# Dilated sample attention in three sub-slots between feed-forward items instead of two

## The chip, the cores and the metric

One Trainium2 chip, all 8 of its cores, one launch. Each core works on its own share of the two prompt sequences (2,048 own positions and 2,048 halo positions before them) and on 16 of the 128 samples (8 new positions each, 128 rows together). No core waits for another. The metric is the device time of the slowest core, in microseconds (us).

## What is computed

One decoder layer for a prompt group and a sample group that share all weights. What touches the change is the dilated attention (B) of the samples, against a cache of 2,048 rows:

```python
DIL_GROUPS = ((128, 1), (512, 4), (2048, 16))
def gather_attn(q, k_all, v_all, dilation, steps):
    idx = (n_past + jnp.arange(t))[:, None] - dilation * jnp.arange(steps + 1)[None, :]
    kg = jnp.take(k_all, idx, axis=1)
    vg = jnp.take(v_all, idx, axis=1)
    sc = jnp.einsum('ntkgd,ntjkd->ntkgj', q, kg) * ATTN_SCALE
    lse = jax.nn.logsumexp(sc, axis=-1)
    p = jnp.exp(sc - lse[..., None])
    o = jnp.einsum('ntkgj,ntjkd->ntkgd', p, vg)
```

Around it: a half-step SwiGLU FFN (`x + 0.5 * ((silu(u @ w_gate) * (u @ w_up)) @ w_down)`), the combined input projection, sliding-window attention (A) with sinks, the gated merge, cross-attention to a memory, and a second half-step FFN.

## The kernel before, in words

The kernel is written by hand for the five engines. `plan` makes one list of steps; each engine's function walks that list in order and emits its own part of each step, and semaphores join the engines. So an engine's instruction order is the order of the steps, and an engine that waits holds up everything of its own that stands behind. TensorE carries the large matmuls; ScalarE (ACT) and VectorE (DVE) empty PSUM and do the softmax; GpSimd (POOL) issues the loads of the cache and does small scalar work; SyncE (SP) issues weight loads and stores.

The first FFN runs over eight blocks of four 128-row tiles. For a block there are 22 items `gu` (L1481: 16 matmuls for gate and up, then tanh on ScalarE at L1706 and two operations on VectorE at L1849 and L1853), then, after the projection of the block before (`qj`, `tq`), six items `dn` (L1502, three parts for each half of the columns, PSUM banks held for four tiles; emptied at L1863). After nearly every item stands a sub-slot with other work. In blocks 1 to 5 this is the prompt's attention; once that is done, from item 12 of block 6 until the end of block 7, it is the attention of the samples (`sample_slot` L678, which calls `slot_sample` L1000). Into the same places the pre-norms are put: `na` (square and sum on ScalarE, L1693, then two small ones on GpSimd, L2037 and L2038), `nb` (VectorE, L1835) and `nc` (8 transposes on TensorE, L1478, copied out of PSUM by VectorE at L1841 for even norms and by ScalarE at L1698 for odd ones). They stand ahead of the sub-slot's own work.

The dilated attention of the samples has 16 units, one for each sample, numbered 0 to 15 here. A unit is

- `kt` 0, 1, 2 (L2178): transposes of the cached keys in three groups, 8, 8 and 4, each into one PSUM bank (L2186), copied out by VectorE (L2362) or ScalarE (L2300) in turn, into one of two key buffers;
- `bs` 0, 1, 2 (L2190): the scores of each group, a mask matmul (L2201) and two more (L2203), and the own keys (L2206, L2208). `bs` p waits for the copy of `kt` p (`self.read(e, s.kt.fill)`);
- `S`: the maxima on VectorE (L2370, L2371), then three exponentials on ScalarE (L2310);
- `T`: 11 transposes of the probabilities (L2244, waiting for all three exponentials), copied by ScalarE (L2337) and VectorE (L2397);
- `V`: 11 matmuls with the cached values (L2255), copied by ScalarE (L2344).

Sliding-window attention of the samples has eight units of its own, worked by `slot_a` (L971): `T` of one (a part of L2244), `V` of the one before it (L2265), and for every second one the key transposes `ka` (L2175, copied by ScalarE at L2293) and the scores `S` (L2220, L2221), which wait for that copy.

What goes into one sub-slot is set by `slot_sample`: `slot_b` (L909, `V` of the unit before, all of `kt`, `bs` and `S`), then `slot_bT` (L962), then `slot_a`; for each third unit `slot_bT` and `slot_a` share a sub-slot, so that three units take eight sub-slots. What is left when block 7 ends is emitted in one piece by `samples_close` (L1013). PSUM banks are given out by `Plan.take` (L58), the longest unused first, leaving out the held ones.

Of the kernel before, what the change touches and what calls it, by code (L numbers as in the profile page):

```python
# [111 lines left out]
class Kernel:  # L112
# [757 lines left out]
    def samples_open(self):  # L870

        self.sgs, self.sbs, self.skt = [], [], []
        self.last_own = self.seq[-1]
        self.step("msk")
        for i in range(4):
            g = Rec()
            g.i, g.kt, g.units = i, None, []
            self.sgs.append(g)
        for s in range(16):
            u = Rec()  # L880
            u.kind, u.s, u.T, u.V, u.ktf = "b", s, None, None, []
            self.sbs.append(u)
        self.plan_qs(self.sbs[0])
        self.plan_bl(0)
        self.plan_al(0)
        self.plan_al(0, True)
        self.plan_bl(0, True)
        self.plan_bl(1)
        self.sample_rest, self.sb_late = 3, False
        self.sa_todo = [(g, h) for g in self.sgs for h in range(2)]  # L890
        self.sb_at = 0
        self.sa_T = self.sa_V = self.sb_T = self.sb_V = None
# [11 lines left out]
        s.oab = [16 * ((self.pl.count.get("oab", 0) + 1 - x) // 2) for x in range(2)]  # L904

    def samples_left(self):
        return bool(self.sa_todo or self.sb_at < 16 or self.sa_T or self.sa_V or self.sb_T or self.sb_V)

    def slot_b(self):  # L909

        if self.sb_V:
            u = self.sb_V
            self.step("V").u = u
            u.V = self.pl.take()
            u.vd = self.pl.nth("v")
            self.sb_V = None
            if u.s < 15:
                self.plan_bl(u.s + 1, True)
        if self.sb_at < 16:
            u = self.sbs[self.sb_at]  # L920
            self.sb_at += 1
            u.S = []
            self.plan_kt(u, 0)
            self.plan_kt(u, 1)
            self.plan_bs(u, 0)
            self.plan_kt(u, 2)
            self.plan_bs(u, 1)
            self.plan_bs(u, 2)
            u.mx = [self.pl.nth("mx") for _ in range(4)]
            u.old = self.sbs[u.s - 1] if u.s else None  # L930
            self.step("S").u = u
            for f in u.S:
                self.pl.drop(f)
            if u.s < 14:
                self.plan_bl(u.s + 2)
            self.sb_T = u
# [63 lines left out]
    def slot_sample(self):  # L1000
        if self.sb_T:
            self.slot_bT()
            if self.sb_at % 3 == 0:
                self.slot_a()
                self.sb_late = False
        elif self.sb_late:
            self.slot_a()
            self.sb_late = False
        else:
            self.slot_b()  # L1010
            self.sb_late = True

    def samples_close(self):  # L1013
        while self.samples_left():
# [2100 lines left out]
```

How the kernel before makes its waits and increments, by code:

```python
    def wait_ge(self, e, sem, value):  # L1435
        if self.met.get(id(sem), 0) < value:
            self.met[id(sem)] = value
            e.wait_ge(sem, value)
# [1 line left out]
    def on(self, ins, sem, value, when=True):  # L1441
        if when and self.met.get(id(sem), 0) < value:
            self.met[id(sem)] = value
            ins._wait_ge(sem, value)
        return ins
# [1 line left out]
    def filled(self, e, f):  # L1448
        self.wait_ge(e, self.full[f.i], f.k)
# [1 line left out]
    def read(self, e, f):  # L1451
        self.wait_ge(e, self.free[f.i], f.fr)
# [1 line left out]
    def empty(self, e, f):  # L1454
        if f.before:
            self.wait_ge(e, self.free[f.i], f.before)
# [1 line left out]
    def wjob(self, e, j):  # L1458
        self.wait_ge(e, (self.s_w if j.first else self.s_wr)[j.slot], j.ready)
# [3 lines left out]
    def pe(self, e):  # L1463
        self.met = {}
        do = {"nc": self.pe_nc, "gu": self.pe_gu, "gh": self.pe_gh, "dn": self.pe_dn, "qj": self.pe_qj, "tq": self.pe_tq, "S": self.pe_S, "T": self.pe_T,
              "V": self.pe_V, "ga": self.pe_ga, "br": self.pe_br, "rows": self.pe_rows, "mq": self.pe_mq, "mk": self.pe_mk, "ot": self.pe_ot,
              "mt": self.pe_mt, "ka": self.pe_ka, "kt": self.pe_kt, "bs": self.pe_bs, "ck": self.pe_ck}
        self.wait_ge(e, self.s_c[0], 16)
        for s in self.steps:
            if s.kind in do:
                do[s.kind](e, s)
# [1 line left out]
    def pe_nc(self, e, s):  # L1473
        n = s.n
        u, f = self.u[n.i % 2], n.tr
        self.wait_ge(e, self.s_u, n.i + 1)
        for k in range(8):
```

## Time and profile before

| | |
|---|---|
| median of 3 runs | 2549.57 us (2547.65 to 2682.84) |
| the profiled execution | 2544.91 us |
| its slowest core (core 0), first to last instruction | 2543.1 us |
| the other seven cores | 2498.8 to 2528.0 us |
| TensorE busy on core 0 | 2296.4 us (90%) |
| the stretch with the samples' attention on core 0 | 1177 to 1512 us |

The profile is one execution, taken on core 0. A row of a timeline has its start, its duration, the engine, the line, the operation, the tiles and how many instructions are merged; in square brackets how long the engine had been idle before it and what it had waited for. The duration of matmuls overlaps with the next row by some tenths.

### The profile page before, as it was taken

Reading aid. Unit: us, or ns where it says so; the run is one execution under the profiler, and the core shown is the slowest. Engines: PE = TensorE matmul, PEld = TensorE weight load, DVE = VectorE, ACT = ScalarE, POOL = GpSimd, SP = SyncE. Lnnn points to the kernel's source line nnn. Section 1 sums busy time; section 2 is a strip of 40 time slices with the busy share of each in tenths; the row PEclk is TensorE's granted clock in tenths of the full one; section 3 lists DMA queues with packets and bytes.
Section 4 is the critical chain, followed back from the end, with each engine's and each line's share of the span. In section 5 each row is a group of like instructions: output and inputs, shape, how many; then the busy total and the mean of one; then the engine's idle time right before and its main releaser. Section 6 shows DMA issues by size and latency. Waiting matters only on the chain.

```text
span 2543.1 us, 39039 instructions; the slowest of 8 cores (2498.8 to 2543.1 us)
## 1 busy us (share of the span) xinstructions
PE 2296.4 (90%) x13976; PEld 1151.5 (45%) x13976; DVE 1205.6 (47%) x2452; ACT 858.5 (34%) x2151; POOL 300.5 (12%) x622
## 2 busy tenths in 40 slices
PE   5989889999899899998999998788999889898997
PEld 2544334454444354444445444434444344344553
DVE  3432144455455455454455334554753743845442
ACT  3211122344344344354434435515132132133211
POOL 2100111001001001004234320101001001000101
PEclk8999989999999999999999999989999999999999
DMA  8998989768878878737766766543657747643432
GB/s 205 148 165 168 193 213 195 212 177 186 228 183 183 216 177 194 214 98 182 179 152 151 183 198 201 189 153 131 220 157 179 253 141 200 240 150 129 169 126 99
DMA packets 126781, 453.69 MB, mean 178 GB/s; under 512 B 21632, under 2 KB 51072, under 8 KB 95872
## 3 DMA queue, kind: packets, MB, share of 16 engines
q1 hardware_dynamic: 97568, 366.96, 44.8%
q0 software_dynamic: 29024, 84.25, 23.3%
q8 instruction: 114, 1.87, 0.3%
q14 instruction: 75, 0.61, 0.1%
HBM read 478.69 MB, written 102.31 MB: 228 GB/s over the span
## 4 chain that ended last, share of the span: by engine, by line
PE 67%; DMA 12%; DVE 7%; ACT 6%; issue 4%; POOL 2%; SPq 1%; POOLq 0%; ACTq 0%; DVEq 0%
PE ps L1491 26%; PE ps L1509 18%; PE ps L2653 3%; PE ps L1525 3%; DMA o_kv<-arena 3%; PE ps L2611 2%; ACT arena L1794 2%; DMA arena<-wl_in 2%; PE ps L1478 2%; DMA arena<-w_gu 2%; PE ps L2631 1%; PE ps L1498 1%; DVE arena L1835 1%; PE ps L2666 1%; PE ps L1621 1%
## 5 line engine op out<-in xcount | busy, mean ns | idle before, releaser
L1491 PE MATMUL ps<-arena 128*128 128x512 bf16 x4224 | 972.5, 387 | 26.2 <-DMA arena<-w_gu 9.4
L1491 PEld LDWEIGHTS ps<-arena 128*128 128x128 bf16 x4224 | 410.9, 100 | 515.3 <-issue 73.8
L1509 PE MATMUL ps<-arena 128*128 128x512 bf16 x2200 | 488.4, 381 | 6.6 <-DMA arena<-wl_d 6.5
L1849 DVE SCALAR_TENSOR_TENSOR arena<-arena,ps 128x512 f32<-128x512 f32 x264 | 181.3, 687 | 405.7 <-ACT arena L1706 405.6
L1509 PEld LDWEIGHTS ps<-arena 128*128 128x128 bf16 x2200 | 212.8, 98 | 261.6 <-issue 17.1
L1706 ACT ACTIVATE arena<-ps 128x512 f32<-128x512 f32 x264 | 158.1, 599 | 468.0 <-PE ps L1491 467.3
L1794 ACT ACTIVATE arena<-ps,arena 128x256 bf16<-128x256 f32 x384 | 176.8, 477 | 191.8 <-DVE arena L1951 191.8
L1835 DVE SCALAR_TENSOR_TENSOR arena<-arena 128x1024 bf16<-128x1024 f32 (+1 forms) x136 | 173.6, 1280 | 140.3 <-POOL arena L2038 132.7
L1853 DVE TENSOR_TENSOR arena<-ps,arena 128x512 bf16<-128x512 f32 x264 | 182.2, 690 | 68.3 <-PE ps L1491 64.3
L1693 ACT ACTIVATE arena<-arena 128x1024 bf16<-128x1024 f32 x136 | 143.3, 1055 | 210.5 <-PE ps L1478 46.8
L2037 POOL TENSOR_SCALAR arena<-arena 128x1 f32<-128x1 f32 x136 | 49.8, 366 | 1383.7 <-ACT arena L1693 1369.8
L1525 PE MATMUL ps<-arena 128*128 128x512 bf16 (+1 forms) x680 | 167.5, 397 | 11.3 <-DMA arena<-wl_in 11.3
L1951 DVE TENSOR_REDUCE arena<-ps 128x2 f32<-128x512 f32 x192 | 122.8, 683 | 47.2 <-PE ps L1608 33.2
L1478 PE MATMUL ps<-arena 128*128 128x128 bf16 x952 | 76.0, 228 | 53.4 <-DVE arena L1835 43.1
L1863 DVE SCALAR_TENSOR_TENSOR arena<-ps,arena 128x512 f32<-128x512 f32 x95 | 64.9, 690 | 119.2 <-PE ps L1509 119.0
L1698 ACT ACTIVATE arena<-ps 128x1024 bf16<-128x1024 bf16 x59 | 60.4, 1025 | 163.6 <-PE ps L1478 163.6
L2611 PE MATMUL ps<-arena 128*128 128x512 bf16 x384 | 97.0, 406 | 10.0 <-DMA arena<-wl_gate 8.0
L1525 PEld LDWEIGHTS ps<-arena 128*128 128x128 bf16 x680 | 66.3, 102 | 84.1 <-issue 24.9
L1478 PEld LDWEIGHTS ps<-arena 128*128 128x128 bf16 x952 | 63.8, 102 | 78.6 <-issue 61.0
L2653 PE MATMUL ps<-arena 128*128 128x512 bf16 x408 | 89.8, 379 | 1.6 <-DMA arena<-wl_out 1.1
L1841 DVE COPY arena<-ps 128x1024 bf16<-128x1024 bf16 x60 | 41.1, 686 | 104.6 <-PE ps L1478 104.6
L1794 ACT ACTIVATION_READ_ACCUMULATOR arena<-ps,arena 128x1 f32 x384 | 80.3, 209 | 0.0
(205 smaller groups left out, 2149.8 us busy)
## 6 DMA issues: line engine op xcount, KB each, us to landing
arena<-wscr SPq DMA_DIRECT2D x69, 1024.0 KB, 7.3
arena<-wl_d SPq DMA_DIRECT2D x48, 1024.0 KB, 6.2
arena<-wl_gu SPq DMA_DIRECT2D x44, 1024.0 KB, 6.2
arena<-wl_d SPq DMA_DIRECT2D x24, 768.0 KB, 6.5
arena<-wl_in SPq DMA_DIRECT2D x16, 1024.0 KB, 15.9
arena<-wl_gate SPq DMA_DIRECT2D x16, 1024.0 KB, 6.6
arena<-hs SPq DMA_DIRECT2D x30, 512.0 KB, 10.7
wscr<-arena SPq DMA_DIRECT2D x12, 1024.0 KB, 16.8
```

The source lines that it names most:

```text
L1478: ins = self.on(e.transpose(out=self.psb(f)[:, k * 128:(k + 1) * 128], in_=u[:, k * 128:(k + 1) * 128], identity=self.identb), self.free[f ...
L1491: ins = self.on(e.matmul(self.ps[f.i][:, 0:512], lhsT=wv[:, w, k, col], rhs=s.b.uTx[:, k, 0:512], start=(k == 0), stop=(k == 7)), self.fre ...
L1509: ins = self.on(e.matmul(self.ps[f.i][:, :], lhsT=s.b.hT[:, s.f0 + k, x * 128:(x + 1) * 128], rhs=wv[:, k, :], start=(s.part == 0 and k == ...
L1525: ins = e.matmul(self.ps[f.i][:, 0:nw], lhsT=self.uTm[:, k, n.col:n.col + 128], rhs=wv[:, k, :], start=(k == 0), stop=(k == 7))
L1693: e.activation(out=self.u[n.i % 2] if n.junk is None else n.junk, in_=self.x[n.t.slot], func=AF.Square, accum_out=self.ss[:, n.i % 8:n.i % ...
L1706: self.on(e.activation(out=t[:, 0:512], in_=self.ps[s.g.i][:, :], func=AF.Tanh, scale=0.5), self.full[s.g.i], s.g.k).then_inc(self.free[s. ...
L1794: ins = e.activation(out=P[:, h * 256:(h + 1) * 256], in_=self.ps[f.i][:, (h % 2) * 256:(h % 2) * 256 + 256], func=AF.Exp, bias=ost[:, k, ...
L1835: self.on(e.scalar_tensor_tensor(out=self.x[n.t.slot] if n.gain == GFINAL else self.u[n.i % 2], in0=self.x[n.t.slot], scalar=self.rs[:, n. ...
L1849: self.on(e.scalar_tensor_tensor(out=t[:, 0:512], in0=t[:, 0:512], scalar=1.0, in1=self.ps[g.i][:, :], op0=ALU.add, op1=ALU.mult), self.fr ...
L1853: self.on(e.tensor_tensor(out=s.b.hT[:, s.f, 0:512], in0=self.ps[u.i][:, :], in1=t[:, 0:512], op=ALU.mult), self.free[g.i], g.fr).then_inc ...
L2611: ins = e.matmul(self.ps[f.i][:, :], lhsT=wv[:, s.w, k, col], rhs=b.uTp[:, k, 0:512], start=(k == 0), stop=(k == 7))
L2653: ins = self.on(e.matmul(self.ps[f.i][:, :], lhsT=act[:, k, x * 128:(x + 1) * 128], rhs=wv[:, k, :], start=(k == 0), stop=(k == s.kc - 1)) ...
```

## The change

`slot_b` now ends after the transposes of two key groups. The scores, the third key group and `S` move to a new `slot_bS`, which runs in the next sub-slot. `slot_bT` and `slot_a` then always share a sub-slot. For each third unit `slot_b` and `slot_bS` share one, so that three units still take eight sub-slots. Where a unit has nothing left, `slot_a` may run alone.

```diff
@@ samples_open
-        self.sample_rest, self.sb_late = 3, False
+        self.sample_rest, self.sb_S = 3, None
@@ samples_left
-        return bool(self.sa_todo or self.sb_at < 16 or self.sa_T or self.sa_V or self.sb_T or self.sb_V)
+        return bool(self.sa_todo or self.sb_at < 16 or self.sa_T or self.sa_V or self.sb_T or self.sb_V or self.sb_S)
@@ slot_b
             u.S = []
             self.plan_kt(u, 0)
             self.plan_kt(u, 1)
+            self.sb_S = u
+
+    def slot_bS(self):
+        if self.sb_S:
+            u = self.sb_S
+            self.sb_S = None
             self.plan_bs(u, 0)
             self.plan_kt(u, 2)
             self.plan_bs(u, 1)
@@ slot_sample
         if self.sb_T:
             self.slot_bT()
-            if self.sb_at % 3 == 0:
-                self.slot_a()
-                self.sb_late = False
-        elif self.sb_late:
             self.slot_a()
-            self.sb_late = False
+        elif self.sb_S:
+            self.slot_bS()
         else:
             self.slot_b()
-            self.sb_late = True
+            if self.sb_at % 3 == 0:
+                self.slot_bS()
+            if not self.sb_S and not self.sb_T:
+                self.slot_a()
```

The lines behind L925 move down by 3 to 6: L2186 of before is L2192 in the changed kernel, L2201 is L2207, L2203 is L2209, L1491 is L1497, L1478 is L1484, L1509 is L1515.

TensorE at unit 1, items 15 and 16 of block 6, before. L1491 are the items' matmuls, L1478 a norm's transposes, L2255 the values of unit 0, L2186 key transposes, L2201 and L2203 scores:

```order
L1491 MATMUL ps<-arena 128x512 x16
L1478 MATMUL ps<-arena 128x128 x8
L2255 MATMUL ps<-arena 128x256 x11
L2186 MATMUL ps<-arena 128x128 x16
L2201 MATMUL ps<-arena 128x512
L2203 MATMUL ps<-arena 128x512 x2
L2186 MATMUL ps<-arena 128x128 x4
L2201 MATMUL ps<-arena 128x512
L2203 MATMUL ps<-arena 128x512 x2
```

The same place in the changed kernel:

```order
L1497 MATMUL ps<-arena 128x512 x16
L1484 MATMUL ps<-arena 128x128 x8
L2261 MATMUL ps<-arena 128x256 x11
L2192 MATMUL ps<-arena 128x128 x16
L1497 MATMUL ps<-arena 128x512 x16
L2207 MATMUL ps<-arena 128x512
L2209 MATMUL ps<-arena 128x512 x2
L2192 MATMUL ps<-arena 128x128 x4
L2207 MATMUL ps<-arena 128x512
L2209 MATMUL ps<-arena 128x512 x2
```

An item's 16 matmuls now stand between the key transposes and the first scores.

TensorE at the third `ka`, after an item `dn` (L1509, L1515) of block 6, before (L2244 probability transposes of attention A, L2265 its values, L2175 its key transposes, L2220 and L2221 its scores):

```order
L1478 MATMUL ps<-arena 128x128 x8
L2244 MATMUL ps<-arena 128x128 x5
L2265 MATMUL ps<-arena 128x64 x5
L2175 MATMUL ps<-arena 128x128 x4
L2220 MATMUL ps<-arena 128x512
```

And in the changed kernel:

```order
L1484 MATMUL ps<-arena 128x128 x8
L2250 MATMUL ps<-arena 128x128 x16
L2271 MATMUL ps<-arena 128x64 x5
L2181 MATMUL ps<-arena 128x128 x4
L2226 MATMUL ps<-arena 128x512
```

The 11 transposes of the dilated unit have moved in front of the 5 of attention A, and with them, on ScalarE, their copy of 1,024 columns ahead of that of `ka`.

TensorE at the end of block 7, unit 15, before (L2588 is the first gate projection):

```order
L1509 MATMUL ps<-arena 128x512 x32
L1478 MATMUL ps<-arena 128x128 x8
L2244 MATMUL ps<-arena 128x128 x11
L1509 MATMUL ps<-arena 128x512 x24
L1478 MATMUL ps<-arena 128x128 x8
L2255 MATMUL ps<-arena 128x256 x11
L2588 MATMUL ps<-arena 128x512 x32
```

And in the changed kernel:

```order
L1515 MATMUL ps<-arena 128x512 x24
L1484 MATMUL ps<-arena 128x128 x8
L2250 MATMUL ps<-arena 128x128 x11
L2261 MATMUL ps<-arena 128x256 x11
L2594 MATMUL ps<-arena 128x512 x32
```

The last unit's transposes and values, with an item `dn` between them before, stand back to back.

## Rows read from the trace of the kernel before

**Rows 1.** The page of the profile: its head and TensorE's share.
```profile
span 2543.1 us, 39039 instructions; the slowest of 8 cores (2498.8 to 2543.1 us)
PE 2296.4 (90%) x13976; PEld 1151.5 (45%) x13976; DVE 1205.6 (47%) x2452; ACT 858.5 (34%) x2151; POOL 300.5 (12%) x622
```

**Rows 2.** Waits of TensorE, 1170 to 1512 us: total us, times, longest.
```profile
PE ps L2201 <- ACT arena L2300: 13.8, 12, 2.1
PE ps L2201 <- DVE arena L2362: 5.6, 7, 1.5
PE ps L2220 <- ACT arena L2293: 5.0, 4, 2.1
```

**Rows 3.** Timeline of TensorE at unit 1, item 15 of block 6.
```profile
1200.67 0.38 PE L2201 MATMUL ps<-arena 128*128 128x512 bf16 x1 [2.08 <-ACT arena L2300]
...
1203.52 4.54 PE L1491 MATMUL ps<-arena 128*128 128x512 bf16 x16
```

**Rows 4.** Timeline of ScalarE at the same place.
```profile
1196.53 1.02 ACT L1698 ACTIVATE arena<-ps 128x1024 bf16<-128x1024 bf16 x1 [1.28 <-PE ps L1478]
1197.45 1.05 ACT L1693 ACTIVATE arena<-arena 128x1024 bf16<-128x1024 f32 x1
...
1198.49 0.88 ACT L2344 ACTIVATE arena<-ps 32x64 f32<-32x64 f32 x4
...
1199.39 1.02 ACT L2300 ACTIVATE arena<-ps 128x1024 bf16<-128x1024 bf16 x1
```

**Rows 5.** Timeline of TensorE at unit 3, item 20, with no norm.
```profile
1237.39 0.38 PE L2201 MATMUL ps<-arena 128*128 128x512 bf16 x1 [1.29 <-ACT arena L2300]
...
1239.31 0.27 PE L2201 MATMUL ps<-arena 128*128 128x256 bf16 x1 [0.24 <-ACT arena L2300]
...
1239.80 3.62 PE L1491 MATMUL ps<-arena 128*128 128x512 bf16 x16
```

**Rows 6.** Timeline of TensorE: first scores of units 2 and 14.
```profile
1220.53 0.38 PE L2201 MATMUL ps<-arena 128*128 128x512 bf16 x1 [1.16 <-DVE arena L2362]
...
1473.26 0.38 PE L2201 MATMUL ps<-arena 128*128 128x512 bf16 x1 [0.54 <-DVE arena L2362]
```

**Rows 7.** Timeline of VectorE and ScalarE, units 0 and 1.
```profile
1181.16 0.42 DVE L2362 COPY arena<-ps 128x512 bf16<-128x512 bf16 x1 [2.15 <-PE ps L2186]
1181.50 1.74 DVE L2370 TENSOR_REDUCE arena<-ps 128x1 f32<-128x512 f32 x3
...
1183.53 0.69 ACT L2310 ACTIVATE arena<-ps,arena 128x512 bf16<-128x512 f32 x1 [3.34 <-DVE arena L2371]
...
1186.78 0.69 DVE L1853 TENSOR_TENSOR arena<-ps,arena 128x512 bf16<-128x512 f32 x1
...
1208.77 1.27 DVE L1835 SCALAR_TENSOR_TENSOR arena<-arena 128x1024 bf16<-128x1024 f32 x1
```

**Rows 8.** Timeline of TensorE: first and third `ka`, and the item behind.
```profile
1191.47 0.38 PE L2220 MATMUL ps<-arena 128*128 128x512 bf16 x1 [0.78 <-ACT arena L2293]
...
1289.51 0.38 PE L2220 MATMUL ps<-arena 128*128 128x512 bf16 x1 [2.08 <-ACT arena L2293]
...
1290.46 8.77 PE L1509 MATMUL ps<-arena 128*128 128x512 bf16 x32
```

**Rows 9.** Timeline of TensorE: item behind unit 7's scores, and unit 15.
```profile
1346.91 4.52 PE L1491 MATMUL ps<-arena 128*128 128x512 bf16 x16
...
1493.32 0.38 PE L2201 MATMUL ps<-arena 128*128 128x512 bf16 x1 [2.08 <-ACT arena L2300]
...
1495.62 7.07 PE L1509 MATMUL ps<-arena 128*128 128x512 bf16 x32
```

**Rows 10.** Timeline at the end of block 7: ScalarE's copy, TensorE's values.
```profile
1503.62 1.02 ACT L2337 ACTIVATE arena<-ps 128x1024 bf16<-128x1024 bf16 x1 [4.95 <-PE ps L2244]
...
1509.21 1.36 PE L2255 MATMUL ps<-arena 128*128 128x256 bf16 x11
```

**Rows 11.** Waits of TensorE, 1510 to 2543 us, for gate weights.
```profile
PE ps L2611 <- DMA arena<-wl_gate: 8.0, 2, 4.2
```

## The prediction

> **What bounds the kernel now.** I read the page's head first: TensorE is busy 2296.4 of 2543.1 us, no other engine half the time [rows 1]. So the kernel is as long as TensorE's work and its waits, and a sub-slot costs what TensorE does in it plus what it waits there. The change moves no work to another engine and adds none, and three units still take eight sub-slots; so only waits can change. Then the waits of TensorE in the stretch of the samples' attention: the first matmul of a group of scores, L2201, waits 13.8 us in all for ScalarE's copies of the transposed keys and 5.6 us for VectorE's, 19.4 together. L2220, the scores of attention A, waits 5.0 us for its own key copy [rows 2]. That is all the change can get at, 1% of the span.
>
> The timeline shows why they wait. In unit 1 the scores wait 2.08 us [rows 3]. On ScalarE there stand ahead of the key copy a norm's copy of 1.02, a norm's square of 1.05 and the value copies of 0.88; the key copy itself takes 1.02 [rows 4]. Without a norm, unit 3 waits 1.29, and 0.24 once more for the third group [rows 5].
>
> **The change, part by part.** I write T for the end of an item's matmuls, and count from it; all numbers are us.
>
> *Waits removed.* The copies of groups 0 and 1 now lie beside a whole item of 16 matmuls, 3.62 [rows 5], so the first score wait goes in the units that get three sub-slots: 0, 1, 3, 4, 6, 7, 9, 10, 12, 13 and 15. Units 2, 5, 8, 11 and 14 still have keys and scores in one sub-slot and keep theirs: five waits, from 1.16 to 0.54, of 5.94 in sum [rows 6]. Four waits of 0.24 for the third group make 0.96 [rows 5]. So removed: 19.4 - 5.94 - 0.96 = 12.5.
>
> *The third group's copy.* It still stands between `bs` 0 and `bs` 2, but now right behind an item, so VectorE's last operation on the item, 0.69, and a norm may stand ahead of it. TensorE comes to `bs` 2 at about T+2.0 behind a norm's transposes (0.45, then 0.65, 0.22 and 0.65 for the groups before). Where ScalarE copies (units 1, 3, 7, 9, 13, 15) it is free: 0.24 each as in [rows 5], of which three were there before, +0.7. Where VectorE copies behind a norm's copy (units 0 and 6), it ends that at T+1.5 and its own 0.42 [rows 7] at 2.1: +0.2 each. In unit 4 the 1.27 of a `nb` [rows 7] stands there too: 0.8 + 0.69 + 1.27 + 0.15 + 0.42 = T+3.35, a wait of 1.4. Units 10 and 12 have no norm: nothing. Together +2.5. Bounds: 0.7 (only the 0.24s), and 12.5 if each of the six units with a norm in that sub-slot waited the dearest copy wait seen, 2.08.
>
> *`ka` behind the dilated transposes.* ScalarE's copy of the probabilities, 1.02 [rows 10], now stands ahead of the `ka` copy in all four `ka` sub-slots; before it did in one. First `ka`: the copy begins 0.64 after the transposes, takes 1.02, then 0.60 and 0.15 of hand-over: scores 2.4 after, TensorE has 0.9 of work; wait 1.5 for 0.78 [rows 8], +0.7. Third: behind an odd norm's copy and a square (as in [rows 4]), and `ka` takes the very bank that the probabilities leave; scores at about T+5.0, work 1.8: wait 3.2 for 2.08 [rows 8], +1.1. Fourth: +0.3. Sum +2.1; bounds 0 and, at 2.08 for each of three, 6.
>
> *A bank.* Behind the first `dn` of block 6, where four banks are held, the scores of attention A take a bank that unit 3's transposes have just filled. ScalarE empties it 1.7 after they start, TensorE is there after 1.05: +0.7; bounds 0 and 1.0 (a whole copy).
>
> *`T` waits for the exponentials.* Their chain is the maxima (1.74 for three, [rows 7]) and then about 2.0 of exponentials; in unit 0 it ended 3.2 behind the last score matmul, and the item lasts 3.5. The margin is 0.25, and a norm on VectorE (units 0, 1, 6, 7) delays the maxima by some 0.3 to 0.5: +0.2 each, +0.8; bounds 0 and 5 (four times a whole `nb`).
>
> *The end.* Unit 15 comes one sub-slot later, so its `T` and `V` stand back to back. A norm's odd copy, 1.02 as in [rows 4], and then the copy of the probabilities, 1.02 [rows 10], put `V` at T+2.8; TensorE is there at T+1.05. Nothing can fill it: +1.75, and the first gate projection is later by that. Before, `V` of 1.36 came with no wait [rows 10]. Bounds 1.0 and 2.1.
>
> *The clock.* Behind the 2.08 wait of unit 1 the next item takes 4.54 in place of 3.62, and the scores before it 2.85 in place of 2.41 [rows 3, 5]; behind that of unit 7 the item takes 4.52 [rows 9]. The granted clock is at its lower level, 1.2 of 2.4 GHz, for a part of these. Behind the 2.08 at the third `ka` the item's 32 matmuls take 8.77 [rows 8], but behind the same wait in unit 15 they take 7.07 [rows 9], so a wait of this size is followed by it three times in four. Units 1 and 7 lose their waits, and with it 0.92 + 0.90 + twice 0.44 = 2.7. I take it whole. Bounds: -2.7, and +5, if the three new waits over 1.4 (unit 4, first `ka`, end) each bring the 1.7 that the third `ka`'s brought (8.77 - 7.07). The Trainium skill ("TensorE: Matmul & The Clock Gate", A second HAM failure mode: psum-queue depth-cycling) states that short idle spells between groups of matmuls are enough to send the clock to half rate and back. By that rule the changed kernel, which keeps shorter waits and gets new ones, has as many slow spells: no 2.7, and the sum would be 2.7 higher. The rows agree in that waits of 2 us can do it; those of 1.5 and less in this stretch were not followed by slow matmuls, which is why I don't go by it.
>
> Sum: -12.5 + 2.5 + 2.1 + 0.7 + 0.8 + 1.75 = -4.6, with the clock -7.3. Behind the stretch the two kernels have the same steps in the same order, so the rest is only shifted. Against the profiled execution: 2544.9 - 7.3 = 2537.6. That execution lies 4.7 below the median of 2549.6, so for the median 2549.6 - 7.3 = 2542.3.
>
> **Rivals.** *A, the gain is given back later.* Behind the stretch TensorE waits 8.0 us for gate weights [rows 11]. If these land when the DMA engines have them and not when TensorE frees a slot, a start 7.3 earlier only waits longer: 2549.6. Against: SyncE issues them when TensorE has finished with the slot, so they move along; a part may stay.
>
> *B, the norms eat it.* The third group's copy stands behind a norm in six units. If each waits 2.08, the sum is -12.5 + 12.5 + 2.1 + 0.7 + 0.8 + 1.75 = +5.4, with no clock returned: 2555. It decides where the waits of `bs` 2 exceed 2.5 + 4.6 = 7.1. For it: norms made the waits of 2.08. Against: they did so on ScalarE, which in these sub-slots mostly carries the norm but not the copy, or the other way round.
>
> *C, the new waits don't come.* Only the first term, 0.7 of the third group, 1.0 of the end and the clock: -12.5 + 0.7 + 1.0 - 2.7 = -13.5, 2536. For it: each new wait is reckoned from durations and hand-overs to some tenths. Against: the end's wait has nothing to cover it.
>
> *D, that the change doesn't do what it says:* the scores wait on in the eleven units, since the copies are held up behind the next item's tanh. The order excludes this, as the copies stand ahead of it; I give it no time of its own.
>
> **How the numbers follow.** Forecast 0.66; A 0.15; B 0.12; C 0.07. Its own range is 2537 to 2547: about 5 to each side, from the bounds of bank, `T` and clock. Medians of the same kernel also lie some 2 us apart. The range of 8 in 10 takes in A and nearly C and B: 2534 to 2555. Of no case does the time lie 51 us away: 2%, about what a measurement of this kernel can tell from no change. Faster by more than that 0.01, within it 0.98, slower 0.01.
>
> **What would show it.** In the profile of the changed kernel: L2207's waits fall from 19.4 to about 9.5 (5.9 of first waits, 3.4 of third-group ones), with a single long one in unit 4; L2226's rise from 5.0 to about 7; L2261 gets a wait of 1.7 at the end, L2250 some tenths; item matmuls of 4.5 no longer stand behind units 1 and 7; the stretch from the first key transposes to the first gate projection is about 7 shorter. Wrong would be: L2207's waits at 15 or more (B), a stretch 7 shorter and a span that isn't (A), or slow item matmuls at new places, which takes the clock's 2.7 back.

## The result, and the profile after

Over 20 runs of each, the changed kernel's median is 2536.57 us, the kernel before's 2548.39; the ratio is 0.9957, with a 95% interval of 0.9941 to 0.9973. That is 11.0 us faster (6.9 to 15.0), 0.4%, and the interval excludes no change. The ratio leaves out the executions in which a die ran at a lower granted clock and took longer. The forecast was 7.3 us. The median of 2536.57 lies 5.7 below the forecast 2542.3, 0.4 below the forecast's own range of 2537 to 2547, and inside its range of 8 in 10, 2534 to 2555. It stands where rival C had put it (2536), so the time alone does not tell the forecast from C; the waits below do.

The profiled execution took 2547.65 us, its slowest core is now core 6. The spans of the cores differ by up to 50 us, and they do so before the change's first instruction: the first key transposes start at 1137.7 to 1177.3 us in the trace of before and at 1142.3 to 1182.6 in the one after. So spans can't be compared core by core. What can is the stretch from the first key transposes to the first gate projection, read on all eight cores: 329.7 to 333.3 us before, mean 331.5; 321.2 to 325.6 after, mean 323.0. It is 8.6 us shorter.

The page after; TensorE works as long as before and is as busy [rows 1]:

```profile
span 2545.8 us, 39045 instructions; the slowest of 8 cores (2495.5 to 2545.8 us)
...
PE 2298.0 (90%) x13976; PEld 1152.5 (45%) x13976; DVE 1204.9 (47%) x2452; ACT 857.8 (34%) x2151; POOL 295.5 (12%) x622
```

TensorE's waits on core 6, 1150 to 1520 us (line, what it waited for, total us, times, longest), which answer to [rows 2]:

```profile
PE ps L2207 <- DVE arena L2368: 5.8, 4, 2.5
PE ps L2207 <- ACT arena L2306: 4.5, 9, 1.4
PE ps L2226 <- ACT arena L2299: 4.3, 4, 1.3
...
PE ps L2261 <- ACT arena L2343: 1.7, 1, 1.7
PE ps L2181 <- ACT arena L2343: 1.6, 1, 1.6
PE ps L2226 <- ACT arena L2343: 0.5, 1, 0.5
PE ps L2271 <- ACT arena L1704: 0.3, 1, 0.3
```

The scores (L2207) waited 19.4 us on core 0 and wait 10.3 here. The waits around `ka` (L2226, L2181, L2271) were 5.0 and are 6.7, now in part for the copy of the probabilities (L2343). The last values (L2261) have a wait that was not there.

Unit 1 on core 0, where the scores waited 2.08 us and the next item took 4.54 [rows 3]:

```profile
1175.47 1.06 PE L2192 MATMUL ps<-arena 128*128 128x128 bf16 x16
1176.36 3.62 PE L1497 MATMUL ps<-arena 128*128 128x512 bf16 x16
1179.81 0.38 PE L2207 MATMUL ps<-arena 128*128 128x512 bf16 x1
...
1181.73 0.27 PE L2207 MATMUL ps<-arena 128*128 128x256 bf16 x1 [0.24 <-ACT arena L2306]
...
1182.22 3.62 PE L1497 MATMUL ps<-arena 128*128 128x512 bf16 x16
```

The item stands over the copies, the scores start at once, and the item behind runs at full clock. Unit 4 has the third group's wait behind a norm's copy and a `nb` on VectorE, and at the end `T` and `V` stand back to back; VectorE and TensorE in unit 4, then TensorE at the end, core 0:

```profile
1250.45 0.68 DVE L1847 COPY arena<-ps 128x1024 bf16<-128x1024 bf16 x1
1251.05 1.28 DVE L1841 SCALAR_TENSOR_TENSOR arena<-arena 128x1024 bf16<-128x1024 f32 x1
1252.24 0.42 DVE L2368 COPY arena<-ps 128x512 bf16<-128x512 bf16 x1
...
1252.91 0.27 PE L2207 MATMUL ps<-arena 128*128 128x256 bf16 x1 [1.14 <-DVE arena L2368]
```

```profile
1474.15 0.78 PE L2250 MATMUL ps<-arena 128*128 128x128 bf16 x11
1476.65 1.36 PE L2261 MATMUL ps<-arena 128*128 128x256 bf16 x11 [1.72 <-ACT arena L2343]
```

Behind the stretch nothing is given back. On core 0 TensorE's waits for gate weights were 8.0 us [rows 11] and are 7.8; as a mean over the cores they went from 8.4 to 7.9, and the time from the first gate projection to the last instruction is 1030.9 us before and 1031.4 after. Core 0 of the changed kernel, 1478 to 2510 us:

```profile
PE ps L2617 <- DMA arena<-wl_gate: 7.8, 2, 4.4
```

### The profile page after: what moved, and what is told of

It reads as the page before. It is cut to its first block, busy times and chain, and to the rows that moved or that the text cites. A ratio compares the mean times of both kernels' runs of the same rounds, so it can differ in the third digit from the quotient of the medians.

```text
span 2545.8 us, 39045 instructions; the slowest of 8 cores (2495.5 to 2545.8 us)
## 1 busy us (share of the span) xinstructions
PE 2298.0 (90%) x13976; PEld 1152.5 (45%) x13976; DVE 1204.9 (47%) x2452; ACT 857.8 (34%) x2151; POOL 295.5 (12%) x622
## 4 chain that ended last, share of the span: by engine, by line
PE 69%; DMA 12%; DVE 7%; ACT 5%; issue 4%; POOL 2%; SPq 1%; POOLq 0%; ACTq 0%; DVEq 0%
PE ps L1497 27%; PE ps L1515 18%; PE ps L1531 4%; PE ps L2659 3%; DMA o_kv<-arena 3%; PE ps L2617 2%; ACT arena L1800 2%; PE ps L1484 2%; DMA arena<-w_gu 2%; PE ps L2637 2%; PE ps L1504 1%; DVE arena L1841 1%; DMA arena<-wscr 1%; PE ps L2672 1%; PE ps L1627 1%
## 5 line engine op out<-in xcount | busy, mean ns | idle before, releaser
L1497 PE MATMUL ps<-arena 128*128 128x512 bf16 x4224 | 973.2, 387 | 30.2 <-DMA arena<-w_gu 12.4
L1497 PEld LDWEIGHTS ps<-arena 128*128 128x128 bf16 x4224 | 410.5, 100 | 519.6 <-issue 80.0
L1515 PE MATMUL ps<-arena 128*128 128x512 bf16 x2200 | 490.3, 382 | 4.9 <-DMA arena<-wl_d 4.9
L1855 DVE SCALAR_TENSOR_TENSOR arena<-arena,ps 128x512 f32<-128x512 f32 x264 | 181.2, 687 | 415.7 <-ACT arena L1712 415.5
L1515 PEld LDWEIGHTS ps<-arena 128*128 128x128 bf16 x2200 | 213.3, 98 | 260.9 <-issue 17.5
L1712 ACT ACTIVATE arena<-ps 128x512 f32<-128x512 f32 x264 | 158.0, 599 | 466.5 <-PE ps L1497 465.8
L1841 DVE SCALAR_TENSOR_TENSOR arena<-arena 128x1024 bf16<-128x1024 f32 (+1 forms) x136 | 173.6, 1280 | 137.0 <-POOL arena L2044 128.0
L1859 DVE TENSOR_TENSOR arena<-ps,arena 128x512 bf16<-128x512 f32 x264 | 182.2, 690 | 69.5 <-PE ps L1497 66.1
L1484 PE MATMUL ps<-arena 128*128 128x128 bf16 x952 | 75.7, 227 | 53.9 <-DVE arena L1841 43.7
L1704 ACT ACTIVATE arena<-ps 128x1024 bf16<-128x1024 bf16 x59 | 60.4, 1024 | 159.9 <-PE ps L1484 159.8
L1484 PEld LDWEIGHTS ps<-arena 128*128 128x128 bf16 x952 | 63.7, 101 | 79.3 <-issue 62.0
L2044 POOL TENSOR_TENSOR arena<-arena 128x1 f32<-128x1 f32 x136 | 79.0, 581 | 11.5
```

The costliest lines, as they stand in the source:

```text
L1484: ins = self.on(e.transpose(out=self.psb(f)[:, k * 128:(k + 1) * 128], in_=u[:, k * 128:(k + 1) * 128], identity=self.identb), self.free[f ...
L1497: ins = self.on(e.matmul(self.ps[f.i][:, 0:512], lhsT=wv[:, w, k, col], rhs=s.b.uTx[:, k, 0:512], start=(k == 0), stop=(k == 7)), self.fre ...
L1515: ins = self.on(e.matmul(self.ps[f.i][:, :], lhsT=s.b.hT[:, s.f0 + k, x * 128:(x + 1) * 128], rhs=wv[:, k, :], start=(s.part == 0 and k == ...
L1712: self.on(e.activation(out=t[:, 0:512], in_=self.ps[s.g.i][:, :], func=AF.Tanh, scale=0.5), self.full[s.g.i], s.g.k).then_inc(self.free[s. ...
L1841: self.on(e.scalar_tensor_tensor(out=self.x[n.t.slot] if n.gain == GFINAL else self.u[n.i % 2], in0=self.x[n.t.slot], scalar=self.rs[:, n. ...
L1855: self.on(e.scalar_tensor_tensor(out=t[:, 0:512], in0=t[:, 0:512], scalar=1.0, in1=self.ps[g.i][:, :], op0=ALU.add, op1=ALU.mult), self.fr ...
```

## The experiments

Each was read on all eight cores of one profiled execution. The stretch is the mean over the cores; "waits" are all of TensorE's waits in it, behind the first key transposes, by the view of waits, as a mean over the cores (without a few of some 0.2 us for which the view names no releaser); "rest" is the difference. "Low clock" is how long the granted clock was at its lower level, 1.2 of 2.4 GHz, within the stretch, from the trace's record of the clock. Two kernels were profiled a second time. All numbers are us.

| kernel | stretch | waits | rest | low clock |
|---|---|---|---|---|
| before | 331.5 | 29.4 | 302.1 | 8.0 |
| before, second profile | 331.9 | 29.1 | 302.8 | 9.6 |
| changed | 323.0 | 21.8 | 301.1 | 7.1 |
| changed, second profile | 323.4 | 21.9 | 301.5 | 8.1 |
| join_only | 337.1 | 31.9 | 305.2 | 13.7 |
| split_1_7 | 335.2 | 29.9 | 305.3 | 14.4 |
| split_others | 326.6 | 23.8 | 302.9 | 10.0 |
| ka_first | 317.8 | 18.1 | 299.8 | 3.4 |
| keys_early | 317.1 | 16.9 | 300.2 | 6.4 |
| end_joined | 324.9 | 22.1 | 302.9 | 10.8 |
| both | 312.6 | 13.1 | 299.5 | 4.8 |
| both_end | 311.9 | 12.1 | 299.8 | 5.7 |

The rest moves with the clock. An estimate from the table: at the lower level work takes twice as long, so half of the low-clock time is lost. The rest less that half is about 297 to 298.3 us in all twelve profiles, while the rest itself runs from 299.5 to 305.3.

**Is it the split? join_only.** The scores go back to the keys' sub-slot in every unit; the grouping of `T` and attention A stays.

```diff
+SPLIT = ()
     def slot_sample(self):
-        if self.sb_T:
+        if self.sb_pad:
+            self.sb_pad = False
+        elif self.sb_T:
...
             if self.sb_at % 3 == 0:
                 self.slot_bS()
+            elif self.sb_S and self.sb_S.s not in SPLIT:
+                self.slot_bS()
+                self.sb_pad = True
```

> The changed kernel with every unit's scores put back into the sub-slot of its key transposes; the sub-slot behind them stays empty, T and attention A still share one. Measured by the stretch from the first key transposes to the first gate projection, mean of the eight cores (331.5 us before, 323.0 changed). Theory (the key copies' waits and the slow clock behind them are the gain, the joining costs some): the first scores' waits are back at 19 to 21 us, the waits around ka and the last values stay at 6 to 7 and 1.7, slow item matmuls stand again behind units 1 and 7, stretch 323.0 + 9.2 + 2.8 = 335. Rival (the gain comes from regrouping T and attention A, the split does nothing): stretch 323.

The scores' waits came as the theory had them. On the slowest core, core 5, 1100 to 1515 us:

```profile
PE ps L2215 <- ACT arena L2314: 14.2, 13, 2.1
...
PE ps L2215 <- DVE arena L2376: 4.8, 7, 1.2
```

The scores wait 19.0 us. The stretch is 337.1, 14.1 above the changed kernel and 5.6 above the one before: without the split the grouping is a loss. The rival falls. 10.1 of the 14.1 are waits; the rest is 4.1 more as well, which the theory had at 2.8. The place of the slow matmuls was forecast half right: they stand behind unit 1 on five cores, behind unit 7 on none, and behind the third `ka` and unit 15 on seven each.

**Which units? split_1_7 and split_others.** The same kernel with `SPLIT = (1, 7)`, and with `SPLIT = (0, 3, 4, 6, 9, 10, 12, 13, 15)`.

> As join_only, but units 1 and 7, whose scores waited 2.08 us and had slow matmuls behind them, are split. Theory with the clock: each loses 2.08 - 0.24 of waiting and 1.35 of slow matmuls, stretch 6.4 shorter than join_only. Rival (the clock falls for another reason and just moves elsewhere): only the waits, 3.7 shorter, with slow items at other places of the same stretch.

> As join_only, but units 0, 3, 4, 6, 9, 10, 12, 13 and 15 are split, not 1 and 7. Theory: first waits of 8.4 go, 1.7 of third-group waits come: 6.7 shorter than join_only, and the slow items behind units 1 and 7 stay. With split_1_7 the two savings should add up to that of the changed kernel over join_only (12 to 13). Rival (clock moves elsewhere): slow items appear behind other waits and the sum of the two falls short by 2 or more.

Both expectations missed. Splitting units 1 and 7 shortens the stretch by 1.9 us, not by 6.4 and not by 3.7; splitting the others by 10.5, not by 6.7. Of the 10.5, 8.1 are waits: the nine first waits that go are 9.6 us on core 0 of join_only, where 8.4 had been set. For units 1 and 7 the waits show what was missed. Core 0 of join_only, scores of units 1 and 2:

```profile
1175.61 0.38 PE L2215 MATMUL ps<-arena 128*128 128x512 bf16 x1 [2.08 <-ACT arena L2314]
1177.53 0.27 PE L2215 MATMUL ps<-arena 128*128 128x256 bf16 x1 [0.24 <-ACT arena L2314]
1193.75 0.38 PE L2215 MATMUL ps<-arena 128*128 128x512 bf16 x1 [0.81 <-DVE arena L2376]
```

and of split_1_7:

```profile
1178.97 0.27 PE L2215 MATMUL ps<-arena 128*128 128x256 bf16 x1 [0.24 <-ACT arena L2314]
1192.73 0.38 PE L2215 MATMUL ps<-arena 128*128 128x512 bf16 x1 [1.76 <-DVE arena L2376]
```

Unit 1 loses its 2.08, but the first wait of unit 2, which isn't split, goes from 0.81 to 1.76; likewise unit 8 behind unit 7, from 1.21 to 2.48. More than half of what the split saves in these two (twice 2.08) is given back by the units behind them (0.95 and 1.27). The split puts the unit's exponentials one item nearer to the next unit. In join_only they run beside the first of two items, and the tanh of the second starts some 1.6 us ahead of the end of that item's matmuls. Attention A's maxima (VectorE L2394) then start 0.50 us after the next item, the one ahead of unit 8. Core 0:

```profile
1326.85 0.60 ACT L1720 ACTIVATE arena<-ps 128x512 f32<-128x512 f32 x1 [1.84 <-PE ps L1505]
...
1330.82 3.63 PE L1505 MATMUL ps<-arena 128*128 128x512 bf16 x16
...
1331.32 0.88 DVE L2394 TENSOR_REDUCE arena<-ps 128x1 f32<-128x512 f32 x2
```

In split_1_7 the same tanh stands behind the exponentials, which end about when the item's matmuls do, and the maxima start 1.78 us after the next item. That is 1.28 later, as much as the wait of unit 8 grew:

```profile
1326.50 0.60 ACT L1720 ACTIVATE arena<-ps 128x512 f32<-128x512 f32 x1
...
1328.85 3.63 PE L1505 MATMUL ps<-arena 128*128 128x512 bf16 x16
...
1330.63 0.88 DVE L2394 TENSOR_REDUCE arena<-ps 128x1 f32<-128x512 f32 x2
```

The trace of the changed kernel shows the rest of the chain at unit 8, from attention A's exponentials on (ScalarE L2326 and L2328 are attention A's exponentials, L1712 the item's tanh; VectorE L1855 and L1859 work on the item, L1841 is a `nb`, L2368 the key copy; the item's matmuls end at 1330.2):

```profile
1330.67 0.20 ACT L2328 ACTIVATE arena<-arena 128x1 f32<-128x1 f32 x1
1330.76 0.59 ACT L1712 ACTIVATE arena<-ps 128x512 f32<-128x512 f32 x1
...
1331.38 0.69 DVE L1855 SCALAR_TENSOR_TENSOR arena<-arena,ps 128x512 f32<-128x512 f32 x1 [1.64 <-ACT arena L1712]
...
1332.11 0.69 DVE L1859 TENSOR_TENSOR arena<-ps,arena 128x512 bf16<-128x512 f32 x1
...
1332.72 1.27 DVE L1841 SCALAR_TENSOR_TENSOR arena<-arena 128x1024 bf16<-128x1024 f32 x1
...
1333.97 0.68 DVE L2368 COPY arena<-ps 128x1024 bf16<-128x1024 bf16 x1
1334.91 0.38 PE L2207 MATMUL ps<-arena 128*128 128x512 bf16 x1 [2.47 <-DVE arena L2368]
```

The same place before the change, where the item's matmuls end at 1360.6:

```profile
1360.27 0.59 ACT L1706 ACTIVATE arena<-ps 128x512 f32<-128x512 f32 x1
...
1360.89 0.69 DVE L1849 SCALAR_TENSOR_TENSOR arena<-arena,ps 128x512 f32<-128x512 f32 x1 [1.64 <-ACT arena L1706]
```

The tanh started 0.3 us before the matmuls' end and now starts 0.6 behind it, so VectorE comes to the key copy 0.9 later, and the wait is 2.47 where it was 1.53.

The two savings of waits, 2.0 and 8.1, add up to the 10.1 between join_only and the changed kernel. The savings of the stretch, 1.9 and 10.5 (12.3 before rounding), fall 1.8 short of 14.1; the rival had set 2. In split_1_7 the slow matmuls did not go: they stand behind unit 8 on seven of the eight cores (up to 4.34 us for an item) and behind the third `ka` on the same seven, and the rest is as in join_only. So the waits are additive, and what the clock did can't be put down to units 1 and 7.

**The waits around `ka`. ka_first.** The key transposes of attention A stand ahead of `T`.

```diff
         if self.sb_T:
+            if self.sa_todo and self.sa_todo[0][1] == 0:
+                self.plan_ka(self.sa_todo[0][0])
             self.slot_bT()
             self.slot_a()
```

> The changed kernel, with the key transposes of attention A put ahead of T in their sub-slot, four times. Theory (the ka copy waits behind the probability copy on ScalarE): the waits around ka, 6.4 us in the changed kernel (4.3 for the copy, 0.5 and 1.6 for banks), fall to 1 or less at the first, second and fourth and to about 2 at the third, which keeps a norm's copy and square ahead; stretch 323.0 - 4 = 319. Rival (these waits are the norms' and the banks', not the copy's): no more than 1 shorter, as the time comes back at T or at the scores.

317.8, 5.2 shorter, of which 3.7 are waits. The waits around `ka` on the slowest core, core 2:

```profile
PE ps L2276 <- ACT arena L2304: 1.1, 1, 1.1
PE ps L2231 <- ACT arena L2348: 1.0, 2, 0.5
PE ps L2232 <- ACT arena L2304: 0.7, 1, 0.7
...
PE ps L2255 <- ACT arena L1709: 0.4, 1, 0.4
...
PE ps L2231 <- ACT arena L2304: 0.2, 1, 0.2
```

3.4 in all on this core, for 6.7 in the changed kernel. The rival falls: the copy of the probabilities was what the `ka` copy waited behind.

**The units left in two sub-slots. keys_early.**

```diff
             self.slot_bT()
             self.slot_a()
+            if self.sb_at % 3 == 2:
+                self.plan_keys(self.sbs[self.sb_at])
```

`plan_keys` emits `kt` 0 and 1, and `slot_b` leaves them out where they are done.

> The changed kernel, with the first two key groups of units 2, 5, 8, 11 and 14 transposed at the end of the sub-slot before, so that an item lies beside their copies too. Theory: their first waits (1.7, 1.4, 2.5, 1.4 and 0.4: 7.4 us in the changed kernel) go, up to 0.24 each stays for the third group and up to 1.4 comes where a norm stands ahead of VectorE's copy (units 2 and 8): 4 to 6 shorter, stretch 317 to 319. Rival (waits of these units are set by the values' and norms' queue whatever the keys do): 322 to 323.

317.1, 5.8 shorter; the scores' waits fall from 10.3 to 5.4, and the rival falls. In units 2 and 8 the third group's copy takes over, behind the norm, with 0.75 and 1.50 on core 0:

```profile
1220.34 0.27 PE L2213 MATMUL ps<-arena 128*128 128x256 bf16 x1 [0.75 <-DVE arena L2374]
...
1358.93 0.27 PE L2213 MATMUL ps<-arena 128*128 128x256 bf16 x1 [1.50 <-DVE arena L2374]
```

**The end. end_joined.**

```diff
-            if self.sb_at % 3 == 0:
+            if self.sb_at % 3 == 0 or self.sb_at == 16:
                 self.slot_bS()
```

> The changed kernel, with only unit 15 put back into one sub-slot, so that its T stands an item ahead of V. Theory: the last values' wait of 1.7 goes, the first scores of unit 15 wait 2.08 again in place of 0.24: stretch 323.0 + 0.1, between 322.5 and 323.5, and the end's term is shown by the wait alone. Rival (the end costs more than its wait, since the gate projection's norms are late as well): 1.5 or more shorter than 323.0 + 1.8 - 1.7.

The last values' wait is gone and the first scores of unit 15 wait 2.08 again: the waits are 22.1, 0.2 above the changed kernel, as expected. The stretch is 324.9 and so outside the 322.5 to 323.5, by a rest that is 1.8 higher. The low-clock time is 3.7 us longer there, half of which is 1.9, so the clock accounts for it. The rival, which had the stretch at 321.6 or less, falls.

**Together. both, both_end.** `both` is ka_first with keys_early; in `both_end` unit 15 also gets its keys early and its scores in the first sub-slot.

> ka_first and keys_early together. Theory (the waits are separate): 323.0 - 5.2 - 5 = 313, between 311.5 and 314.5. Rival (they share a queue on ScalarE, and one's gain is the other's wait): 316 or more.

> As both, and unit 15 treated as a third unit (keys early, scores and T each one sub-slot sooner). Theory: the last values' wait of 1.7 goes too and nothing comes back, stretch 311 to 312; time 8.6 + 12 = about 20 us below the kernel before, ratio 0.991 to 0.993. Rival (what is saved in the stretch is given back behind it, at the waits for gate weights): ratio 0.995 or more, as the changed kernel's.

312.6 and 311.9, both as expected, and the rival of 316 falls. The savings of waits add up: 3.7 + 4.9 = 8.6, measured 8.7. In `both_end` the last values' wait of 1.7 goes, but unit 15's third group waits 1.03 where it waited 0.24, so that 1.0 is left; that nothing comes back was wrong. Timed over 5 rounds, both_end has a ratio of 0.9921 to the kernel before (0.9892 to 0.9951), about 20 us faster (12 to 27); its stretch is 19.6 shorter. What is saved in the stretch arrives at the end, as far as an interval of this width can tell. It is the best version found; its interval and the changed kernel's overlap by little.

**How well it repeats. before_2, after_2.**

> The kernel before once more, unchanged, to see how far the stretch and its part beyond TensorE's waits repeat (331.5 us, of which 29.4 waits and 302.1 the rest, in the first profile). Theory: waits within 0.5 of 29.4, as they follow from the order; the rest moves with the clock, 301 to 304. Rival (the rest is work and repeats as the waits do): 302.1 within 0.3.

> The changed kernel once more, unchanged (first profile: 323.0 us, waits 21.8, rest 301.1). Theory: waits within 0.5 of 21.8, rest 300 to 303, so that the change's part in the clock, 2.7 in the prediction and 1.0 in the first pair of profiles, can't be told to better than about 1.5 by a pair. Rival (the clock's part is settled by the order, and 1.0 is its size): the rest is 1.0 less than that of before_2 within 0.3.

Stretch 331.9 and 323.4, the difference 8.5 again. The waits repeat within 0.3, the rest within 0.7. The rest of the two kernels differs by 1.3, at the edge of what the rival allowed for it and inside the theory's range; the rival's other half, that the rest of before repeats within 0.3, does not hold.

## Why the prediction was right, and where not

- *The waits removed* (12.5) and *the third group's copy* (+2.5): net 10.0 less was forecast, the scores' waits fell by 9.2 on core 0 (19.4 to 10.2). Over all cores they fell by 10.9, from 21.2 to 10.3: on five cores unit 0 waited 1.1 to 2.0 too. On cores 0, 2 and 4 the first keys had come 4.8 to 5.9 us late and the matmuls behind them ran slow (16 key transposes in 1.86 us on core 0, in 1.05 on core 1), which hid the wait. I read one core. The single terms were off in both directions. Unit 4 waits 1.14 for a forecast of 1.4, and units 0 and 6 nothing for 0.2 each.
- *"Units 2, 5, 8, 11 and 14 ... keep theirs"* was the step that failed. Units 2 and 8 went from 1.16 and 1.53 to 1.62 and 2.47 on core 0. The split of the unit ahead lengthens them, by 0.95 and 1.27 in split_1_7. I had followed the delayed exponentials to `T`, not to the next item's tanh and from there, through VectorE and attention A's maxima and exponentials, to the tanh and the key copy behind. The forecast had a single long wait, in unit 4; the longest is unit 8's.
- *`ka` behind the dilated transposes* (+2.1) and *a bank* (+0.7): the waits around `ka` rose by 1.7 in all, from 5.0 to 6.7 on core 6 and by 1.6 over all cores. The third wait is 0.31, 1.55 and 0.78 in a row, 2.6 in sum for a forecast of 3.2; the bank costs 0.52. ka_first confirms the cause.
- *`T` waits for the exponentials* (+0.8): no such wait is in the changed kernel's list, so this term was nothing.
- *The end* (+1.75): 1.72 measured, and end_joined makes it go.
- *The clock* (-2.7): mis-sized. The rest of the stretch, in which it must lie, fell by 1.0 and 1.3 in the two pairs of profiles. The low-clock time fell by only 0.9 and 1.5 us, worth about half of that (an estimate). In the profile after no item behind units 1 and 7 is slow, as forecast. But before, too, the item behind unit 1 was slow (over 3.75 us) on two of the eight cores only and that behind unit 7 on four, and after, slow matmuls stand at new places: in the item behind unit 0's keys on four cores (4.15 to 5.69 us), those on which the first keys came latest (2.4 to 6.1 us of waiting), and behind unit 8 on three. At the third `ka` they stand on five cores, for four before. The prediction had named such new places as a sign of being wrong: "slow item matmuls at new places, which takes the clock's 2.7 back". It came, and took back more than half. The case that the prediction set aside, as many slow spells and no 2.7, was somewhat nearer. I took core 0's two slow spells for a price of the two waits on every core.
- Sum of the waits: forecast -4.6, measured -7.5 (29.4 to 21.8); with the rest, -8.6 for a forecast of -7.3. That the sums lie so near is in part luck: 2.9 too little from the waits and some 1.5 too much from the clock offset each other. The time fell by 11.0, with 6.9 to 15.0 allowing both.
- *Rival A* falls: the waits for gate weights did not grow (8.4 us before, 7.9 after, as a mean over the cores), and both_end's 19.6 in the stretch come with about 20 in the time. *Rival B* needed waits above 7.1 for the third group; they are below 3. *Rival C* (-13.5) had the new waits away; only those of `T` were, and the stretch fell by 8.6 and not by 13.5, though the time lies where C had it. *Rival D* falls by core 0 of the changed kernel: in none of the eleven units does the first score wait.

## What to carry to other kernels

Put other work of the waiting engine between a transpose and what reads its copy, and look at every unit, not only at those changed: the one behind gets the delayed softmax, its tanh and its norm in front of its own copy. Where two copies for one waiting engine stand on another, issue the one that is waited for first; four moved groups of four transposes gave 5 us here. And where cores start a stretch up to 40 us apart, compare the stretch itself over all cores. Its mean repeated here within 0.5 us, where twenty runs of each kernel left an interval of 8 us on the difference of the times.

## What was not expected of the hardware

TensorE's slow spells don't follow a given wait. The third `ka` on core 3 has the same waits in two executions of the changed kernel. In the first, the item behind ran at full clock:

```profile
1253.26 0.40 PE L2181 MATMUL ps<-arena 128*128 128x128 bf16 x4 [1.55 <-ACT arena L2343]
1254.44 0.38 PE L2226 MATMUL ps<-arena 128*128 128x512 bf16 x1 [0.78 <-ACT arena L2299]
...
1255.38 7.08 PE L1515 MATMUL ps<-arena 128*128 128x512 bf16 x32
```

In the second:

```profile
1287.51 0.40 PE L2181 MATMUL ps<-arena 128*128 128x128 bf16 x4 [1.55 <-ACT arena L2343]
1288.69 0.38 PE L2226 MATMUL ps<-arena 128*128 128x512 bf16 x1 [0.78 <-ACT arena L2299]
...
1289.64 8.77 PE L1515 MATMUL ps<-arena 128*128 128x512 bf16 x32
```

What does follow is a tendency: the rest of the stretch was 305.2 and 305.3 us in the two kernels with the most slow spells and 30 to 32 of waits, and 299.5 to 300.2 in the four with 12 to 18. The Trainium skill ("TensorE: Matmul & The Clock Gate", A second HAM failure mode: psum-queue depth-cycling) has short idle spells send the clock to half rate and back; these rows agree as a tendency over the stretch. The kernels with 22 to 29 of waits lie between, at 301.1 to 302.9, without an order among them, and a single execution moves by 0.4 to 0.7. The sum of the waits does not settle it either: split_1_7 has 0.5 to 0.8 us more of them than the kernel before, and 2.5 to 3.2 more rest. Which of the waits costs a slow spell in a given execution stays open.
